# An interleaved order in two mixers, and four unread products behind nine layer norms

**Trace summary.** One profiled execution on the slowest core, in us unless ns is written; L12 is line 12 of the kernel. 1 busy time (PEld: TensorE's weight loads), 2 busy tenths in 40 slices (PEclk: granted clock), 3 DMA queues, 4 the chain that ended last, 5 costly groups with the idle time before them and its releaser, 6 DMA issues.

```text
span 2314.4 us, 40616 instructions
## 1 busy us (share of the span) xinstructions
PE 2120.6 (92%) x17634; PEld 1910.9 (83%) x17634; DVE 1226.7 (53%) x2205; ACT 875.5 (38%) x1262; POOL 710.1 (31%) x316
## 2 busy tenths in 40 slices
PE   4989998999989989999999898899999998889997
PEld 3867876889887867898999885699989997758897
DVE  6155445764683447653642665564264518547652
ACT  0442111454453223543433444243343334344543
POOL 0340001314573003126314550131551175204124
PEclk9998998999999899999999998899999999979999
DMA  8564441455443003554445340244435443304552
GB/s 327 224 269 147 148 148 73 151 196 182 146 144 130 2 2 128 185 196 165 164 165 182 128 149 16 91 165 174 172 146 172 175 173 119 109 19 146 182 189 85
DMA packets 49681, 340.43 MB, mean 147 GB/s; under 512 B 6368, under 2 KB 8416, under 8 KB 8672
## 3 DMA queue, kind: packets, MB, share of 16 engines
q1 hardware_dynamic: 49504, 337.84, 40.5%
HBM read 336.77 MB, written 1.05 MB: 146 GB/s over the span
## 4 chain that ended last, share of the span: by engine, by line
PE 80%; DVE 12%; ACT 2%; issue 2%; DMA 2%; POOL 1%; SPq 0%; ACTq 0%; POOLq 0%; DVEq 0%
PE bank L529 79%; DMA ada_ring<-ada 2%; POOL ring_low L2451 1%; DVE arena L1842 1%; DVE arena L1870 1%; PE bank L535 1%; DVE arena L1827 1%; ACT high L1429 1%; DVE small L1837 1%; DVE arena_parts L1865 1%; DVE ada_ring L2359 1%; DVE arena L1857 0%; DVE ZZ L2051 0%; DVE arena L2402 0%; DVE arena L2039 0%
## 5 line engine op out<-in xcount | busy, mean ns | idle before, releaser
L529 PE MATMUL bank<-arena_parts,high 128*128 128x272 f32 (+2 forms) x4512 | 1025.4, 315 | 60.2 <-ACT arena_parts L1454 38.0
L529 PEld LDWEIGHTS bank<-arena_parts,high 128*128 128x128 f32 x4512 | 749.3, 191 | 110.1 <-issue 49.0
L529 PE MATMUL bank<-arena_parts,ring_low 128*128 128x272 f32 (+2 forms) x2736 | 781.9, 288 | 0.0
L1429 ACT ACTIVATE high<-ring 128x2048 fp32r<-128x2048 f32 x237 | 453.1, 1914 | 675.8 <-PE bank L529 593.0
L2451 POOL TENSOR_TENSOR ring_low<-ring,high 128x2048 fp32r<-128x2048 f32 x105 | 486.4, 4636 | 702.0 <-ACT high L1429 702.0
L529 PEld LDWEIGHTS bank<-arena_parts,ring_low 128*128 128x128 f32 (+1 forms) x2736 | 523.5, 191 | 0.9
L1878 DVE TENSOR_TENSOR ring_low<-ring,high 128x2048 fp32r<-128x2048 f32 x132 | 307.7, 2331 | 181.8 <-ACT high L1429 181.8
L529 PE MATMUL bank<-hidden_high,high 128*128 128x256 f32 (+1 forms) x1056 | 303.2, 287 | 0.0
L529 PE MATMUL bank<-hidden_low,high 128*128 128x256 f32 (+1 forms) x1056 | 301.1, 285 | 0.0
L529 PE MATMUL bank<-hidden_high,ring_low 128*128 128x256 f32 (+1 forms) x1056 | 300.1, 284 | 0.0
L2451 POOL TENSOR_TENSOR hidden_low<-arena,hidden_high 128x256 fp32r<-128x256 f32 (+1 forms) x132 | 111.8, 849 | 575.9 <-DVE hidden_high L1894 575.7
(11 more groups left out here) (322 smaller groups left out, 2274.1 us busy)
## 6 DMA issues: line engine op xcount, KB each, us to landing
ring<-stream SPq DMA_DIRECT2D x269, 1024.0 KB, 4.8
ada_ring<-ada SPq DMA_DIRECT2D x48, 1024.0 KB, 5.9
con<-consts SPq DMA_DIRECT2D x1, 1542.5 KB, 11.2
con<-consts SPq DMA_DIRECT2D x1, 1040.0 KB, 6.9
arena<-xin SPq DMA_DIRECT2D x1, 1024.0 KB, 11.5
out<-arena SPq DMA_DIRECT2D x2, 512.0 KB, 2.9
prob_even<-consts SPq DMA_DIRECT2D x1, 320.0 KB, 11.5
par<-params SPq DMA_DIRECT2D x1, 272.5 KB, 9.5
```

The lines of the kernel that those rows point to most:

```text
L529: ins = nc.tensor.matmul(o, l, r, start=start, stop=stop_, skip_group_check=True)
L1429: act(high[:, q % HIGHS], ring[:, s % RING], ACT.Copy).then_inc(a.sig(high_ready), 1)
```

**Timings so far.**

| what | us |
|---|---|
| median of 3 runs (2315.39 to 2318.57) | 2317.63 |
| profiled execution | 2316.52 |
| its span | 2314.4 |
| TensorE matmuls busy | 2120.6 (92%) |
| VectorE / ScalarE / GpSimd busy | 1226.7 / 875.5 / 710.1 |

**Computes.**

```
h = layer_norm(ALPHA * h + 0.5 * swiglu(h, ...))
z, xbc, dt, fq, fk, fv, f, cq, ckv, k_rope = split(h @ w_in)
y_ssd = ssd_mixer(z, xbc, dt)        # 8 heads: (C B^T * exp(decays)) @ x, + skip, * silu(z), rms norm in 2 groups
y_fox = fox_mixer(fq, fk, fv, f)     # 4 heads of causal softmax attention with a forget bias
y_mla = mla_mixer(cq, ckv, k_rope)   # 4 heads of causal softmax attention, latent keys
h = layer_norm(ALPHA * h + concat(y_ssd, y_fox, y_mla) @ w_out)
h = layer_norm(ALPHA * h + 0.5 * swiglu(h, ...))
```

**Modification.** Four products of 512 columns, of the constants by themselves, are put behind the last sum of nine of the ten norms; nothing reads their result. In the two mixers of the second block the instructions of TensorE, ScalarE and VectorE stay, but for waits, the same, in another order: running sums, logits, state space pairs and masks of the first heads alternate, and the sums of squares of the state space output come between later attention heads. Running sums use banks 4 to 7 in place of 0 to 3, and two of the four buffers of probabilities move into the spare region behind the exponents.

```diff
         def prob(h):
-            return (prob_even, arena[:, 2, 4:7], arena[:, 6, 0:3], arena[:, 6, 3:6])[h % 4]
+            o = 8 * 432 + 3 * TALL * (h % 2)
+            return (prob_even, arena[:, 2, 4:7])[h % 4] if h % 4 < 2 else spare[:, o:o + 3 * TALL].rearrange("p (i t) -> p i t", i=3)
...
+            def keep_warm(n, b):
+                for _ in range(n):
+                    mm(bank[b][:, :], cm("mean"), con[:, 0:512], True, True)
+
-            def norm(T):
+            def norm(T, last=False):
...
                 mm(bank[5][:, 0:T], cm("mean"), tl(9, 7, T), False, True, hold=True).then_inc(told(5, "vector"), 1)
+                if not last:
+                    keep_warm(4, 7)
...
# TensorE, mixer
-                for h in range(8):
-                    b = h % 4
+                def running_sum(h):
+                    b = (6, 7, 4, 5, 4, 5, 4, 5)[h]
                     if h < 4:
                         eng.wait_ge(*freed(b))
-                    elif h % 2 == 0:
-                        eng.wait_ge(sloped, pe.nth(sloped))
+                    else:
+                        eng.wait_ge(sloped, pe.nth(sloped, 3 if h == 4 else 1))
...
-                for j in range(4):
+                def state_space(j):
...
+                for h in range(4):
+                    running_sum(h)
+                for b in range(4):
+                    eng.wait_ge(*freed(b))
                 logits(0)
-                eng.wait_ge(a2p, pe.nth(a2p))
-                for g in range(2):
...
+                running_sum(4)
+                running_sum(5)
+                state_space(0)
+                running_sum(6)
+                running_sum(7)
+                state_space(1)
+                eng.wait_ge(logits_masked, pe.nth(logits_masked, 6))
+                logits(1)
+                state_space(2)
+                state_space(3)
+                eng.wait_ge(sloped, pe.nth(sloped, 2))
                 for p in range(4):
-                    if p == 0:
-                        eng.wait_ge(logits_masked, pe.nth(logits_masked, 6))
-                        logits(1)
                     for e in range(2):
                         turned(2 * p + e)
                     if p < 2:
                         eng.wait_ge(logits_masked, pe.nth(logits_masked, 6))
                         logits(p + 2)
+                    if p == 0:
+                        eng.wait_ge(a2p, pe.nth(a2p))
+                        for g in range(2):
+                            eng.wait_ge(*freed(6 + g))
+                            for k in range(2):
+                                m = mm(bank[6 + g][:, 0:T], cm("ones"), tl(2, 2 * g + k, T), k == 0, k == 1, hold=k)
...
                     attended(p)
...
-                norm(after_mixer(l))
+                norm(after_mixer(l), l == DEPTH - 1)
...
# ScalarE, mixer: decays(j) is the exponential of L1716, behind `sloped`
+                decays(0)
+                decays(1)
                 exps(0)
                 exps(1)
-                for h in range(8):
...
+                decays(2)
+                decays(3)
+                exps(2)
+                exps(3)
+                eng.wait_ge(v2a, a.nth(v2a))
+                act(arena[:, 2, 0:4, 0:T], arena[:, US, 0:4, 0:T], ACT.Square).then_inc(a.sig(a2p), 1)
+                turned(0)
+                turned(1)
+                turned(2)
+                exps(4)
+                turned(3)
+                exps(5)
+                attended(0)
+                turned(4)
+                exps(6)
+                turned(5)
+                exps(7)
+                eng.wait_ge(v2a, a.nth(v2a))
+                act(small[:, 0:2, 0:T], small[:, 0:2, 0:T], ACT.Sqrt).then_inc(a.sig(a2v), 1)
+                attended(1)
+                turned(6)
+                turned(7)
                 attended(2)
                 attended(3)
...
# VectorE, mixer
-                slopes(0)
-                slopes(1)
-                weighted(0)
-                slopes(2)
-                weighted(1)
-                ssd_out(l, 0)
-                slopes(3)
-                weighted(2)
-                ssd_out(l, 1)
-                weighted(3)
-                ssd_out(l, 2)
-                ssd_out(l, 3)
...
+                slopes(0)
+                slopes(1)
+                weighted(0)
                 masked(0)
                 masked(1)
+                slopes(2)
+                weighted(1)
+                ssd_out(l, 0)
+                slopes(3)
+                weighted(2)
+                ssd_out(l, 1)
+                masked(2)
+                weighted(3)
+                masked(3)
+                ssd_out(l, 2)
+                ssd_out(l, 3)
+                finish(0)
+                finish(1)
                 for g in range(2):
                     eng.wait_ge(full_for_vector[6 + g], v.nth(full_for_vector[6 + g]))
                     nv.tensor_scalar(small[:, g, 0:T], bank[6 + g][:, 0:T], 1.0 / 256, EPS_LN, ALU.mult, ALU.add).then_inc(v.sig(free["vector"][6 + g]), 1)
-                for h in range(8):
-                    if h < 6:
-                        masked(h + 2)
-                    if h == 3:
-                        nv.memset(cols[:, 59:60], 0.0).then_inc(v.sig(v2a), 1)
+                nv.memset(cols[:, 59:60], 0.0).then_inc(v.sig(v2a), 1)
+                for h in range(2, 6):
                     finish(h)
-                    if h == 5:
-                        eng.wait_ge(a2v, v.nth(a2v))
-                        nv.reciprocal(small[:, 0:2, 0:T], small[:, 0:2, 0:T]).then_inc(v.sig(vstep), 1)
+                    masked(h + 2)
+                finish(6)
+                finish(7)
+                eng.wait_ge(a2v, v.nth(a2v))
+                nv.reciprocal(small[:, 0:2, 0:T], small[:, 0:2, 0:T]).then_inc(v.sig(vstep), 1)
```

More of the change, by code:

```diff
@@ L354, in first_and_second_block @@
         sloped, decayed = sem("exponents_ready"), sem("decayed_grams_ready")
+        decays_ready = sem("decays_ready")
         logits_masked, probs_ready, probs_turned = sem("logits_masked"), sem("probabilities_ready"), sem("probabilities_turned")
@@ L1297, in mixer @@
                             m.then_inc(closing(b, "vector"), 1)
-                for h in range(8):
-                    b = h % 4
+                def running_sum(h):
+                    b = (6, 7, 4, 5, 4, 5, 4, 5)[h]
                     if h < 4:
                         eng.wait_ge(*freed(b))
-                    elif h % 2 == 0:
-                        eng.wait_ge(sloped, pe.nth(sloped))
+                    else:
+                        eng.wait_ge(sloped, pe.nth(sloped, 3 if h == 4 else 1))
                     mm(bank[b][:, 0:T], cm("sel12", P, P * h), arena[:, 9, 5, 0:T], True, True,
                        hold=True).then_inc(told(b, "vector"), 1)
-                for j in range(4):
+                def state_space(j):
                     b = 6 + j % 2
-                    eng.wait_ge(*freed(b))
+                    if j > 1:
+                        eng.wait_ge(*freed(b))
                     eng.wait_ge(decayed, pe.nth(decayed))
@@ L1317, in mixer @@
                                 m.then_inc(closing(b, "vector"), 1)
-                eng.wait_ge(sloped, pe.nth(sloped, 2))
                 def logits(p):
@@ L1380, in mixer @@
                         logits(p + 2)
+                    if p == 0:
[4 more added lines that the diff above has]
+                                m = mm(bank[6 + g][:, 0:T], cm("ones"), tl(2, 2 * g + k, T), k == 0, k == 1, hold=k)
+                                if k:
+                                    m.then_inc(closing(6 + g, "vector"), 1)
                     attended(p)
@@ L1713, in mixer, with decays @@
                     act(MV[0:sn, i], bank[b][0:sn, 256:512], ACT.Copy).then_inc(a.sig(free["scalar"][b]), 1)
[L1714 to L1718, removed]
+                def decays(j):
+                    eng.wait_ge(sloped, a.nth(sloped, 2))
+                    act(EE[:, 2 * j:2 * j + 2], EE[:, 2 * j:2 * j + 2], ACT.Exp).then_inc(a.sig(decays_ready), 1)
                 def exps(h):
@@ L1737, in attended @@
                     act(tl(US, 4 + p, T), bank[b][:, 0:T], ACT.Copy).then_inc(a.sig(free["scalar"][b]), 1)
+                decays(0)
+                decays(1)
                 exps(0)
                 exps(1)
-                for h in range(8):
-                    if h < 6:
-                        exps(h + 2)
-                    turned(h)
-                    if h == 3:
[L1746 to L1749, removed]
+                decays(2)
[20 more added lines that the diff above has]
+                turned(7)
                 attended(2)
@@ L2359, in slopes @@
                             nv.tensor_scalar(EE[0:sn, h, PK[i]:PK[i] + T - s0], bank[b][0:sn, s0:T], decay_col(i, h, sn), 0.0,
-                                             ALU.add, ALU.min).then_inc(v.sig(sloped if h % 2 and i == 2 else vstep), 1)
```

(38 more changed lines are left out.)

**Estimate beforehand.** TensorE was taken to set the pace almost everywhere; 2 x 9 us for the mixers plus 1 us for the norms made 19 us of gain, from 2317.63 us to 2298 us, range 2284 to 2308 us.

**After the run.** The kernel needs nearly the same time, 0.34% less.

| | us |
|---|---|
| before, median of 7 runs (2315.39 to 2323.24) | 2321.57 |
| after, median of 7 runs (2304.65 to 2313.28) | 2309.72 |
| after / before | 0.9966, 95% interval 0.9949 to 0.9982 |
| span of the profiled execution, before / after | 2314.4 / 2308.0 |

The measured ratio puts the gain at 0.34%, 7.9 us of 2321.57 us, with an interval of some 4 to 12 us; the two medians are 11.9 us apart.

The account below looks back on a forecast made before the run.

Parts of the forecast that it names:

- The unread products behind the norms: Behind nine norms, four unread products hold TensorE's clock; mostly lengthens its wait for GpSimd, so 0 to 3 us gained.
- the gap: Behind a layer norm TensorE stands 4.31 us until the first normalized tiles arrive; four products should fill 3.5 to 5.5 us.
- The mixers: In the two mixers, the new order fills state space waits with logits and does masks and exponentials early: 9 us each.
- the chain of durations: In each mixer, work followed through TensorE, VectorE, ScalarE, VectorE by measured durations ends about 11 us sooner.
- The term for the dips: In each mixer the clock still dips in places, so 9 us is taken where the durations gave about 11 us.
- New waits on VectorE and ScalarE: In the mixers, VectorE on the sums of squares before head 2 and a 3.53 us reciprocal at the end, already counted.
- The way to the other side: Mixers at half clock throughout, fill products overrunning 4.31 us: each mixer loses about 8 us, near 2335 us; slower 0.03.

**Why the prediction had the direction right and the size wrong.**

The main cause of the measured outcome: the gain is the new order of the mixers, and half clock inside them took back 11.7 us of the 18.0 us that the order gave with the clock held. The unread products behind the norms added nothing. With the new order alone the kernel ran at 0.995 (0.993 to 0.997) of before, with the unread products behind the norms alone at 1.0012 (0.9996 to 1.0028). With the new order and unread products in the mixers' own waits, with the granted clock at 1.00 through the logits, it ran at 0.9902 (0.9881 to 0.9923). A mixer is measured here from the first products of its state space and attention part to the start of its output projection, in one profiled execution of each kernel.

- **The unread products behind the norms were forecast at 0 to 3 us of gain in all, with 1 us in the sum.** Their mechanism was right: the gap they fill is off the path, because the next block of weights comes from GpSimd at its own time, and TensorE's wait for it grew from 6.9 to 18.7 us in all (16.8 us with the products alone, 9.6 us with the order alone). What the forecast left out is that this longer wait, 1.3 to 2.5 us in a stage, can itself be followed by a drop of the clock, and the stretch behind it is on the path. Behind the first norm the granted clock was 0.69 over 5.5 us. In the profiled execution of the change four stages behind norms were 1.6, 1.7, 2.3 and 2.7 us longer than before, 8.2 us in all, and with two more products in that wait three of them were back within 0.1 us of before. That is one execution of each kernel: by the runs of the products alone their worth is at most 0.9 us, and may be a loss of up to 6.5 us (0.28%).
- **The mixers were forecast at 9 us each, 11 us by the chain of durations less 2 us for dips of the clock. The term for the dips was mis-sized.** In the profiled execution of the change they gave 4.35 and 1.89 us. Where unread products in their waits held the clock, the two mixers were 10.24 and 7.74 us shorter than before, 18.0 us together: the chain, at 22 us for both, was 4 us too good. The dips, set at 4 us for both, took 18.0 - 4.35 - 1.89 = 11.7 us; that is the failed step. Their size differs between executions: with the new order alone the mixers gave 7.50 and 4.99 us, so 5.5 us were lost. In the kernel after the change both groups of logits behind the first turned probabilities took 7.03 and 7.15 us, against 4.41 us at full clock: 5.4 us in the first mixer alone (before the change one of the two groups was slow, 6.78 and 4.41 us). The output projection began at half clock in all of these kernels (granted clock 0.50 before, 0.53 after, 0.50 with the mixers' waits filled), so it does not explain the difference.
- **Why the dips stayed.** The new order packs the state space part densely and then leaves TensorE 2.47 us without work, until VectorE has written the last state space outputs and the first probabilities; the logits behind that wait start at half clock. With two unread products in that wait, and one ahead of some of the transposes, they ran at full clock. The Trainium skill, "TensorE: Matmul & The Clock Gate", section "HAM oscillation — how this bites in real kernels", describes a wait that lowers the clock so that the next tile starts slow, and the traces agree for the first of the two groups: the same 24 records take 7.03 us behind the bare wait and 4.41 us behind the filled one. The second group stands behind waits of 0.40 and 1.04 us; with the new order alone it ran at full clock behind the same waits (4.41 us), so what slowed it in the profiled execution of the change (7.15 us) is not shown.
- **New waits on VectorE and ScalarE were in the sum and did not decide.** After the change VectorE does stand 9.38 us ahead of the sums of squares, and TensorE 2.37 us ahead of the output projection. But with the clock held, and that order unchanged, the two mixers were 5.5 us shorter than with the new order alone, and the median of the kernel was 11.2 us lower. They took a part all the same: TensorE's wait for VectorE ahead of the output projection grew from 1.82 to 3.20 us.
- **The way to the other side**, mixers at half clock throughout and fill products that overrun the gap, did not come: the four products took 3.60 us of a gap of 4.31 us. Its first half came in part.

What stays open is the average price of the clock's drops behind the norms. Two more products in the wait for GpSimd held the clock there and made four stages 1.6 to 2.7 us shorter in one execution, yet the median was 2307.22 us (ratio 0.996, 0.9945 to 0.9975), not apart from the 0.9966 of the change.

**What to carry to other kernels.**

Before half clock is fought, ask what ends the stretch: behind the norms another engine's work did, so a faster start only made a longer wait, and the longer wait could move the drop to a place where it counts. When an order is made denser, look for the waits that it leaves (here one of 2.47 us), since the products behind them may pay for them at half clock; a forecast by a chain of durations should be made at both levels of the clock behind each such wait. A few unread products in waits on the path, ending before the data came, shortened the two mixers by 5.5 us here in single executions and brought the median down by 11.2 us, half of which the mixers do not account for; the same trick off the path was worth nothing (ratio 1.0012).

**What was not expected of the hardware.**

The same instructions take different times in different executions, and the granted clock differs with them. The gated delta-rule stage, whose program differs between these kernels only by unread products at its start, took 285.6 us before, 280.5 us after, 285.9 us with the new order of the mixers alone, 281.0 us with the products behind the norms alone, 285.9 us with two more products in the wait for GpSimd, and 278.5 us with products in the mixers' waits. In the first, the third and the last of these kernels its instructions are the same. From 165 us into that stage to its end it was 120.60 us at a mean granted clock of 0.89 before, 115.50 us at 0.94 after, and 113.40 us at 0.97 in the kernel with products in the mixers' waits. That swing of 7.4 us is as large as the gain of the change, so single profiles of this kernel can't be compared by their spans, only stage by stage. The Trainium skill, "TensorE: Matmul & The Clock Gate", section "Part 1: The HAM clock gate (the "warmup" mystery)", says that the gate's window runs free of the kernel and that the point of the change of clock varies from run to run; the three times of the same instructions, 285.6, 285.9 and 278.5 us, agree with it.
